# Expert rows gathered 128 at a time with empty slots dropped, store indices copied early, the last loads on two queues

## The chip, the cores and the metric

One core of a Trainium2 chip runs the whole program. The metric is the device time of one execution in microseconds. Kernels are compared by the median of several runs; the profile comes from one execution of its own.

## The reference

The layer takes x of 512 tokens by 1024 features in float32. A mixer block (three gated branches fed by one input projection) is added to x, then a mixture of experts, then comes a last RMSNorm:

```
h = rms_norm(x);  x = x + mixer(h)                       # dense, all tokens
h = rms_norm(x)                                          # 512 x 1024
group  = argmax(h @ w_group)                             # 1 of 4 groups per token
top 2 of the 8 experts of that group, softmax weights * group probability
y[token] = sum over its 2 experts  w * ( silu(h @ w1[e]) * (h @ w3[e]) ) @ w2[e]
out = rms_norm(x + y)
```

Each of 32 experts has w1 and w3 of 1024x512 and w2 of 512x1024, 6 MiB in all, so every execution reads 192 MiB of expert weights. There are 512 x 2 = 1024 assignments of a token to an expert; how many an expert gets is known only when the router has run.

## The kernel before, in words

**Stages.** Until about 660 us TensorE (PE) does the dense mixer. From about 660 to 690 us VectorE (DVE) works out the routing in a chain of short steps, each waiting for the one before (`step`). From about 690 to 1193 us the expert loop runs. Then each token's two results are loaded, weighted, added to x and normalised.

**Items.** An expert's tokens are cut into items of up to 64 slots (`SLOTS`). The routing gives each assignment a position: item times 64 plus a place. `is_q` (which place) and `is_item` (which item, times the row's number) are 0/1-like tables, and 8 matmuls of them (L504) make, for every place and item, the row to fetch: `filled`. An empty slot holds a number past the last row. DVE turns `filled` into `row_x`, the row to read (for an empty slot the last token), and `row_y`, the half rows to write (for an empty slot a spare row behind the real ones). Items run in pairs, s = 0 and 1; the loop has 18 pairs here, which is 36 items.

**One item on PE.** The gathered rows `xg` (token by feature, item 0 of the pair on partitions 0 to 63, item 1 on 64 to 127) are transposed once per pair (`rows_T`, L518), scaled by DVE into `xgT`, and multiplied by w1 and w3 (`up`, L524: 16 products, each of them two instructions in the trace). ScalarE (ACT) and DVE make silu times the other half, PE transposes it (L569), and `down` (L533) multiplies by w2. The outputs of the two halves of the 1024 features lie on partitions 0 to 63 and 64 to 127 of one tile, `ey`, which ACT copies out of PSUM (L771).

**Weights.** SP streams them in expert order into three buffers: `next_expert` loads half of w13 when PE has passed half of `up` of the expert three before, the other half when `up` is done, and w2 when its `down` is done. Each load is 2 MiB and waits in SP's one DMA queue behind those issued earlier.

**POOL in the loop.** For each pair: store item 0, fetch the rows of the pair after next, store item 1. A fetch copies 64 indices (`next_rows`, L887), waits for the copy, and issues an indirect DMA from DRAM `hs` (L880), per item. A store waits until `ey` is copied, copies 64x2 indices (`item_rows`, L913), and issues two indirect DMAs to DRAM `ys` (L904), one per feature half. A table `less`, which DVE works out after the first pair's rows are in, says which items have 32 rows or fewer; for these the DMAs take 32 rows, and 64 otherwise. The first four fetches always take 64.

**End.** When all stores and loads have landed POOL signals `all_stored`; SP then issues 8 loads of 512 KiB, `got`, two per block of 128 tokens (L324), and DVE combines them (L1357), with ACT and DVE for the last norm (L781, L783, L1363, L1365).

Of the kernel before, what the change touches and what calls it, by code (L numbers as in the profile page):

```python
# [19 lines left out]
F32 = mybir.dt.float32  # L20
F32R = mybir.dt.float32r
I32 = mybir.dt.int32
# [5 lines left out]
P = 128  # L28
# [12 lines left out]
RUN = ITEMS + 4  # L41
RING = 3
# [6 lines left out]
WARM = 4  # L49
CREDIT = 2  # L50
# [16 lines left out]
def build(nc, xT, stream, params, wsT, bs, wr, rbias, gfin, w13, w2, consts, out):  # L67
    with ExitStack() as ctx:
# [109 lines left out]
        filled = small_tile("filled", [P, RUN])  # L178
        past = small_tile("past", [P, RUN])
        row_y = small_tile("row_y", [P, RUN, 2], U32)  # L180
        row_x = small_tile("row_x", [P, RUN], U32)
        reach = small_tile("reach", [P, E])
        lessf = small_tile("lessf", [P, RUN])
        less = small_tile("less", [P, RUN], I32)
        item_rows = [small_tile(f"item_rows{s}", [SLOTS, 2], U32) for s in range(2)]
        next_rows = [small_tile(f"next_rows{s}", [SLOTS, 1], U32) for s in range(2)]
# [6 lines left out]
        is_q = at("is_q", [P, 2 * TT, SLOTS], F32, R9)  # L193
        is_item = at("is_item", [P, 2 * TT, RUN], F32, R9 + 4 * KB)
# [14 lines left out]
        ys = nc.dram_tensor("ys", [2 * T + RUN * SLOTS, D], F32, kind="Internal").ap()  # L209
# [3 lines left out]
        def bank(name, shape):  # L213
# [22 lines left out]
            value_scaled""".split()  # L236
# [14 lines left out]
        def _(sp):  # L251
# [70 lines left out]
            for t in range(TT):  # L322
                for k in range(2):
                    sp.dma_start(got[k][t][:, :], ys[k * T + t * P:k * T + (t + 1) * P, :]).then_inc(gathered[t], 16)  # L324
# [7 lines left out]
        def _(pe):  # L332
# [219 lines left out]
            pe.wait_ge(S["xg_ld"], 32)  # L552
            rows_T()
            with pe.Fori(0, pairs) as i:
                for s in range(2):
# [7 lines left out]
                    if s == 1:  # L563

                        pe.wait_ge(S["xg_ld"], i * 32 + 64)
                        rows_T()
# [9 lines left out]
        def _(act):  # L576
# [198 lines left out]
            with act.Fori(1, pairs) as i:  # L775
                for s in range(2):
                    item(s, 2 * i + s, 32 * i)

            for t in range(TT):
# [7 lines left out]
        def _(pool):  # L787
# [88 lines left out]
            def half_empty(n):  # L876
                return pool.value_load(less[0:1, ds(n, 1)], min_val=0, max_val=1) == 1

            def fetch_rows(s, rows):
                nc.gpsimd.indirect_dma_start(  # L880
                    xg[s * SLOTS:s * SLOTS + rows, :], None, hs[:, :],
                    bass.IndirectOffsetOnAxis(ap=next_rows[s][0:rows, :], axis=0),
                    bounds_check=T - 1).then_inc(S["xg_ld"], 16)

            def rows_of(n, s):

                nc.gpsimd.tensor_copy(next_rows[s][:, :], row_x[0:SLOTS, ds(n, 1)]).then_inc(S["x_rows"], 1)  # L887
                pool.wait_ge(S["x_rows"], n + 1)
                pool.sem_inc(S["x_fetch"], 1)

            def fetch_pair(i):

                short = [half_empty(2 * i + s) for s in range(2)]
                pool.wait_ge(S["xgT_ps"], i)
                for s in range(2):
                    rows_of(2 * i + s, s)
                    with pool.If(short[s]):
                        fetch_rows(s, SLOTS // 2)
                    with pool.Else():
                        fetch_rows(s, SLOTS)  # L900

            def store_rows(s, rows):
                for j in range(2):
                    nc.gpsimd.indirect_dma_start(  # L904
                        ys_halves, bass.IndirectOffsetOnAxis(ap=item_rows[s][0:rows, j:j + 1], axis=0),
                        ey[s][j * SLOTS:j * SLOTS + rows, :], None,
                        bounds_check=2 * (2 * T + RUN * SLOTS) - 1).then_inc(y_st[s], 16)

            def store(n, s):

                short = half_empty(n)
                pool.wait_ge(S["y_copied"], n + 1)
                nc.gpsimd.tensor_copy(item_rows[s][:, :], row_y[0:SLOTS, ds(n, 1), :].rearrange("p a j -> p (a j)"))\  # L913
                    .then_inc(S["y_rows"], 1)
                pool.wait_ge(S["y_rows"], n + 1)
                pool.sem_inc(S["y_store"], 1)
                with pool.If(short):
                    store_rows(s, SLOTS // 2)
                with pool.Else():
                    store_rows(s, SLOTS)  # L920

            pool.wait_ge(S["rows_stored"], 16 * TT)
# [4 lines left out]
            for n in range(4):  # L927
                if n == 2:
                    pool.wait_ge(S["xgT_ps"], 1)
                rows_of(n, n % 2)  # L930
                fetch_rows(n % 2, SLOTS)
            pool.wait_ge(S["rows_ready"], 2)
            pool.wait_ge(S["tab_ready"], 1)
            pairs = pool.value_load(tab[0:1, T_N:T_N + 1], min_val=PAIRS_MIN, max_val=ITEMS // 2)
            with pool.Fori(0, pairs) as i:
                store(2 * i, 0)
                fetch_pair(i + 2)
                store(2 * i + 1, 1)
            stored = pool.snap(pairs * 32)
# [502 lines left out]
```

## Time and profile before

| what | value |
|---|---|
| median of 3 runs | 1227.3 us (1226.41 to 1228.67) |
| the profiled execution | 1224.88 us, its span 1223.1 us |
| PE busy | 1093.1 us, 89% of the span |
| DVE / ACT / POOL busy | 457.6 / 286.8 / 462.0 us |
| DMA over the span | 289.20 MB, 236 GB/s in the mean |
| queue q1 (loads and stores issued by SP) | 271.03 MB, 56.5% of 16 engines |
| queue q0 (all that POOL issues) | 17.85 MB, 4.0% of 16 engines |

The span goes from the first to the last instruction; the execution's time is 1.8 us longer. A DMA share of 1.0 in a stretch means that all 16 DMA engines moved data all the time. The granted clock is a share of 2.4 GHz: 0.5 is 1.2 GHz.

### The profile page before, as it was taken

Reading aid. Unit: us, or ns where it says so; the run is one execution under the profiler, and the core shown is the slowest. Engines: PE = TensorE matmul, PEld = TensorE weight load, DVE = VectorE, ACT = ScalarE, POOL = GpSimd, SP = SyncE. Lnnn points to the kernel's source line nnn. Section 1 sums busy time; section 2 is a strip of 40 time slices with the busy share of each in tenths; the row PEclk is TensorE's granted clock in tenths of the full one; section 3 lists DMA queues with packets and bytes.
Section 4 is the critical chain, followed back from the end, with each engine's and each line's share of the span. In section 5 each row is a group of like instructions: output and inputs, shape, how many; then the busy total and the mean of one; then the engine's idle time right before and its main releaser. Section 6 shows DMA issues by size and latency. Waiting matters only on the chain.

```text
span 1223.1 us, 14611 instructions
## 1 busy us (share of the span) xinstructions
PE 1093.1 (89%) x4844; PEld 683.3 (56%) x4845; DVE 457.6 (37%) x705; ACT 286.8 (23%) x362; POOL 462.0 (38%) x460
## 2 busy tenths in 40 slices
PE   7999999999999999999996488888888888888780
PEld 4888888888788888888874233333332333333220
DVE  5999997644465055411214600011000100010005
ACT  5322332223454244322323001011101110010002
POOL 4544566556783455444430222222222222222120
PEclk8999999999999999999998699999999999999895
DMA  6222222222232232232297499999999999999975
GB/s 222 77 96 104 103 103 83 89 103 103 88 118 70 103 143 97 103 106 76 102 392 284 155 389 409 394 401 400 408 391 389 402 409 409 405 412 413 408 283 213
DMA packets 31752, 289.20 MB, mean 236 GB/s; under 512 B 4704, under 2 KB 4848, under 8 KB 12400
## 3 DMA queue, kind: packets, MB, share of 16 engines
q1 hardware_dynamic: 25856, 271.03, 56.5%
q0 software_dynamic: 5872, 17.85, 4.0%
q8 instruction: 14, 0.23, 0.1%
q14 instruction: 10, 0.08, 0.0%
HBM read 278.25 MB, written 10.62 MB: 236 GB/s over the span
## 4 chain that ended last, share of the span: by engine, by line
PE 79%; DVE 6%; DMA 5%; issue 4%; POOL 3%; ACT 3%; SPq 0%; POOLq 0%; DVEq 0%; ACTq 0%
PE mm L524 19%; PE mm L339 15%; PE mm L338 15%; PE mm L340 14%; PE mm L533 11%; DMA ew<-in_w 3%; POOL w_lo L794 2%; PE st L569 1%; DVE eup L1346 1%; DVE eact L1348 1%; ACT esig L764 1%; ACT eactT L766 1%; POOL sqv_sum L836 1%; DMA xt<-in_xT 1%; PE st L456 1%
## 5 line engine op out<-in xcount | busy, mean ns | idle before, releaser
L794 POOL TENSOR_TENSOR w_lo<-w_raw,w_hi 128x512 fp32r<-128x512 f32 x216 | 281.7, 1336 | 241.6 <-ACT w_hi L584 241.6
L524 PE MATMUL mm<-ew,xgT 128*64 128x512 f32 x1152 | 258.9, 602 | 5.7 <-DMA ew<-in_w 3.9
L338 PE MATMUL mm<-h_hi,w_hi 128*128 128x512 f32 x576 | 225.4, 391 | 0.0
L339 PE MATMUL mm<-h_lo,w_hi 128*128 128x512 f32 x576 | 224.3, 389 | 0.0
L340 PE MATMUL mm<-h_hi,w_lo 128*128 128x512 f32 x576 | 224.3, 389 | 0.0
L524 PEld LDWEIGHTS mm<-ew,xgT 128*64 128x64 f32 x1152 | 86.0, 139 | 172.4 <-issue 166.4
L1346 DVE TENSOR_TENSOR eup<-mm,esig 128x256 f32<-128x256 f32 x36 | 15.3, 425 | 440.2 <-ACT esig L764 440.2
L533 PE MATMUL mm<-ew,eactT 128*64 128x512 f32 x576 | 149.4, 666 | 28.6 <-ACT eactT L766 28.6
L1035 DVE SCALAR_TENSOR_TENSOR tr<-zb_pad,par,tr 128x512 f32<-128x512 f32 x232 | 154.8, 746 | 0.0
L584 ACT ACTIVATE w_hi<-w_raw 128x2048 fp32r<-128x2048 f32 x54 | 103.2, 1912 | 115.6 <-PE mm L340 109.2
L338 PEld LDWEIGHTS mm<-h_hi,w_hi 128*128 128x128 f32 x576 | 108.1, 188 | 23.4 <-issue 0.7
L339 PEld LDWEIGHTS mm<-h_lo,w_hi 128*128 128x128 f32 x576 | 108.1, 188 | 23.2 <-issue 0.7
L340 PEld LDWEIGHTS mm<-h_hi,w_lo 128*128 128x128 f32 x576 | 108.1, 188 | 22.7
L533 PEld LDWEIGHTS mm<-ew,eactT 128*64 128x64 f32 x576 | 43.8, 152 | 111.1 <-issue 111.1
L913 POOL COPY item_rows<-row_y 64x2 uint32 x36 | 6.5, 181 | 227.3 <-ACT ey L771 227.3
L904 POOL DMA_INDIRECT ys<-ey,item_rows x72 | 65.2, 906 | 46.8 <-issue 25.8
L764 ACT ACTIVATE esig<-mm 128x256 f32<-128x256 f32 x36 | 13.8, 384 | 254.4 <-PE mm L524 254.4
L771 ACT ACTIVATE ey<-mm 128x512 f32<-128x512 f32 x36 | 21.5, 597 | 166.5 <-PE mm L533 166.5
L880 POOL DMA_INDIRECT xg<-hs,next_rows x40 | 39.4, 985 | 39.4 <-POOL next_rows L887 25.6
L569 PE MATMUL st<-cst,eact 128*128 128x128 f32 x72 | 15.8, 301 | 31.9 <-DVE eact L1348 31.9
L1161 DVE TENSOR_TENSOR sig<-mm,sig 128x512 f32<-128x512 f32 x16 | 11.1, 692 | 87.0 <-PE mm L340 87.0
L887 POOL COPY next_rows<-row_x 64x1 uint32 (+1 forms) x40 | 8.9, 223 | 90.0 <-PE tr L518 82.6
(261 smaller groups left out, 1186.5 us busy)
## 6 DMA issues: line engine op xcount, KB each, us to landing
ew<-in_w SPq DMA_DIRECT2D x96, 2048.0 KB, 24.9
w_raw<-in_stream SPq DMA_DIRECT2D x54, 1024.0 KB, 4.8
got<-ys SPq DMA_DIRECT2D x8, 512.0 KB, 6.8
w_raw<-in_stream SPq DMA_DIRECT2D x4, 512.0 KB, 8.8
xt<-in_xT SPq DMA_DIRECT2D x4, 512.0 KB, 8.6
x1T<-in_xT POOLq DMA_DIRECT2D x1, 2048.0 KB, 10.4
hs<-h SPq DMA_DIRECT2D x4, 512.0 KB, 5.4
out_dram<-x_tok SPq DMA_DIRECT2D x4, 512.0 KB, 2.6
```

The source lines that it names most:

```text
L338: nc.tensor.matmul(acc[:, :], w_hi[s][:, j, k, :], hi[:, k, :], start=(k == 0), stop=False)
L339: nc.tensor.matmul(acc[:, :], w_hi[s][:, j, k, :], lo[:, k, :], start=False, stop=False)
L340: last = nc.tensor.matmul(acc[:, :], w_lo[s][:, j, k, :], hi[:, k, :], start=False, stop=(k == K - 1))
L524: last = nc.tensor.matmul(mm[s][0][j * SLOTS:(j + 1) * SLOTS, :], xgT[:, k, s * SLOTS:(s + 1) * SLOTS], ew13[w][:, k, j, :], start=(k == 0 ...
L533: last = nc.tensor.matmul(mm[s][1][j * SLOTS:(j + 1) * SLOTS, :], eactT[s][:, c % 2, (c // 2) * SLOTS:(c // 2 + 1) * SLOTS], ew2[w][:, c, ...
L569: last = nc.tensor.transpose(st[s][:, c * P:(c + 1) * P], eact[s][:, c * P:(c + 1) * P], ident)
L584: A(w_hi[s][:, :, :, :], w_raw[s][:, :, :, :], ACT.Copy).then_inc(S["w_hi_ready"], 1)
L794: last = TTo(w_lo[s][:, :, at_k, :], w_raw[s][:, :, at_k, :], w_hi[s][:, :, at_k, :].bitcast(F32), ALU.subtract)
L880: nc.gpsimd.indirect_dma_start(xg[s * SLOTS:s * SLOTS + rows, :], None, hs[:, :], bass.IndirectOffsetOnAxis(ap=next_rows[s][0:rows, :], ax ...
L904: nc.gpsimd.indirect_dma_start(ys_halves, bass.IndirectOffsetOnAxis(ap=item_rows[s][0:rows, j:j + 1], axis=0), ey[s][j * SLOTS:j * SLOTS + ...
L1035: STT(conv_acc[s], z, w, conv_acc[s], ALU.mult, ALU.add).then_inc(S["tap_done"], 1)
L1346: TTo(eup[s][:, :], mm[s][0][:, 0:FF // 2], esig[s][:, :], ALU.mult).then_inc(S["eup_ready"], 1)
```

## The change

Positions are now cut by 128 (`RUNS` = 26 pairs) as well as by 64. `is_q` gets 128 columns, so that one set of 8 matmuls gives the 128 rows of a pair, item 0 in the upper and item 1 in the lower half. A second set of 32 matmuls gives, per s, the rows to store on 128 partitions, once per feature half. A pair is fetched by one indirect DMA and an item is stored by one, each with a list of 128 entries; entries past the end (empty slots) are dropped, without an error. `xg` is cleared once beforehand, and `less` is gone. The first two fetches take their indices straight from `row_x`. Indices of both stores of a pair are copied ahead (`store_rows`), the second when the store before it of the same s has landed. PE does two products of constants before it waits for the table and the first rows. ACT issues four of the eight last loads.

```diff
-                last = nc.tensor.matmul(st[1][0:SLOTS, 0:RUN], is_q[:, a, :], is_item[:, a, :],
+                last = nc.tensor.matmul(st[1][:, 0:RUNS], is_q[:, a, :], is_item[:, a, :],
                                         start=(a == 0), stop=(a == 2 * TT - 1))
             last.then_inc(S["rows_ps"], 1)
+            for s in range(2):
+                at_s = slice(s * SLOTS, (s + 1) * SLOTS)
+                for a in range(2 * TT):
+                    for j in range(2):
+                        last = nc.tensor.matmul(mm[1][1][j * SLOTS:(j + 1) * SLOTS, s * RUNS:(s + 1) * RUNS],
+                                                is_q[:, a, at_s], is_item[:, a, :],
+                                                start=(a == 0), stop=(a == 2 * TT - 1))
+            last.then_inc(S["rows_ps"], 1)
+            for _ in range(WARM_ROWS):
+                nc.tensor.matmul(mm[0][1][:, :], ident, cst[:, 0:T], start=True, stop=True)
             pe.wait_ge(S["tab_ready"], 1)
...
-            pe.wait_ge(S["xg_ld"], 32)
+            pe.wait_ge(S["xg_ld"], 16)
             rows_T()
...
+            act.wait_ge(S["all_stored"], 1)
+            for t in range(TT):
+                act.dma_start(got[1][t][:, :], ys[T + t * P:T + (t + 1) * P, :]).then_inc(gathered[t], 16)
...
+            def fetch_rows(rows):
                 nc.gpsimd.indirect_dma_start(
+                    xg[:, :], None, hs[:, :], bass.IndirectOffsetOnAxis(ap=rows, axis=0),
+                    bounds_check=T - 1, oob_is_err=False).then_inc(S["xg_ld"], 16)
+            def fetch_pair(i):
+                pool.wait_ge(S["xgT_ps"], i)
+                nc.gpsimd.tensor_copy(next_rows[:, :], row_x[:, ds(i, 1)]).then_inc(S["x_rows"], 1)
+                pool.wait_ge(S["x_rows"], i - 1)
                 pool.sem_inc(S["x_fetch"], 1)
+                fetch_rows(next_rows[:, :])
+            def store_rows(i, s, stored):
+                if stored is not None:
+                    pool.wait_ge(y_st[s], stored)
+                nc.gpsimd.tensor_copy(item_rows[s][:, :], row_y[:, s, ds(i, 1)]).then_inc(S["y_rows"], 1)
+            def store(i, s):
+                n = 2 * i + s
+                pool.wait_ge(S["y_rows"], n + 1)
                 pool.wait_ge(S["y_copied"], n + 1)
                 pool.sem_inc(S["y_store"], 1)
+                nc.gpsimd.indirect_dma_start(
+                    ys_halves, bass.IndirectOffsetOnAxis(ap=item_rows[s][:, :], axis=0), ey[s][:, :], None,
+                    bounds_check=4 * T - 1, oob_is_err=False).then_inc(y_st[s], 16)
+            nc.gpsimd.memset(xg[:, :], 0.0).then_inc(S["xg_clear"], 1)
...
+            fetch_rows(row_x[:, 0:1])
+            pool.wait_ge(S["xgT_ps"], 1)
+            fetch_rows(row_x[:, 1:2])
...
+            store_rows(0, 0, None)
+            store_rows(0, 1, None)
+            store(0, 0)
+            fetch_pair(0 + 2)
+            store(0, 1)
+            with pool.Fori(1, pairs) as i:
+                store_rows(i, 0, 16 * i)
+                store_rows(i, 1, 16 * i)
+                store(i, 0)
                 fetch_pair(i + 2)
+                store(i, 1)
...
-            V.memset(lessf[:, ITEMS:], 1.0).then_inc(S["preset_done"], 1)
-            dve.wait_ge(S["preset_done"], 5)
+            for part, s in ((slice(0, SLOTS), 0), (slice(SLOTS, P), 1)):
+                TS(to_128[:, part], cst[:, C_Q:C_Q + SLOTS], float(s * SLOTS), None, ALU.add).then_inc(S["preset_done"], 1)
+                slots = cst[part, C_SLOT:C_SLOT + RUN].rearrange("p (i s) -> p s i", s=2)
+                V.tensor_copy(slot_of[part, :], slots[:, s, :]).then_inc(S["preset_done"], 1)
+                TS(half_of[part, :, :], slots, 2.0, float(s), ALU.mult, ALU.add).then_inc(S["preset_done"], 1)
+            dve.wait_ge(S["preset_done"], 10)
...
-            step(TTo(is_q[:, :, :], over(cst[:, C_Q:C_Q + SLOTS], [P, 8, SLOTS], 1), over(q8, [P, 8, SLOTS], 2),
+            step(TTo(is_q[:, :, :], over(to_128[:, :], [P, 8, P], 1), over(q8, [P, 8, P], 2),
                      ALU.is_equal))
...
-            step(TTo(past[part, :], past[part, :], filled[part, :], ALU.add))
-            step(TS(row_x[part, :], past[part, :], float(T - 1), None, ALU.min))
+            step(TTo(row_x[:, :], past[:, :], filled[:, :], ALU.add))
             dve.sem_inc(S["rows_ready"], 1)
-            for j in range(2):
-                step(TS(row_y[part, :, j], filled[part, :], 2.0, float(j), ALU.mult, ALU.add))
...
             dve.sem_inc(S["tab_ready"], 1)
+            dve.wait_ge(S["rows_ps"], 2)
+            step(STT(row_y[:, :, :].rearrange("p s i -> p (s i)"), mm[1][1][:, 0:2 * RUNS], 2.0,
+                     half_of[:, :, :].rearrange("p s i -> p (s i)"), ALU.mult, ALU.add))
+            dve.sem_inc(S["rows_ready"], 1)
```

## Rows read from the trace of the kernel before

**Rows 1.** Stretches in us: length, busy time per engine, PE clock, DMA share, GB/s.

```profile
0.00:612.00 612.00, 601.89 (x2650) 492.43 (x2652) 353.90 (x488) 212.84 (x218) 330.58 (x263) 0.99 0.29 104
698.00:1178.00 480.00, 417.17 (x1866) 145.98 (x1864) 50.05 (x104) 47.19 (x104) 107.69 (x170) 0.95 1.01 402
```

**Rows 2.** Who waited for whom, PE, 680 to 1200 us: total, times, longest.

```profile
PE mm L524 <- DMA ew<-in_w: 3.9, 2, 3.5
```

**Rows 3.** PE in order of time, 1140 to 1193 us: start, length, instruction.

```profile
1147.69 10.02 PE L524 MATMUL mm<-ew,xgT 128*64 128x512 f32 x32 [3.50 <-DMA ew<-in_w]
1157.64 1.09 PE L518 MATMUL tr<-cst,xg 128*128 128x128 f32 x8
1164.02 7.04 PE L524 MATMUL mm<-ew,xgT 128*64 128x512 f32 x32
1179.20 7.09 PE L524 MATMUL mm<-ew,xgT 128*64 128x512 f32 x32 [0.36 <-DMA ew<-in_w]
```

**Rows 4.** DMA queues from 698 to 1178 us: packets, MB, share of 16 engines.

```profile
q0 software_dynamic: 4608, 12.20, 7.1%
```

**Rows 5.** All engines in order of time, 660 to 701 us.

```profile
661.53 0.18 DVE L1230 RECIPROCAL small<-small 128x4 f32<-128x4 f32 x1 [0.62 <-ACT small L741]
664.01 0.29 DVE L1242 TENSOR_TENSOR elog<-lg,ghot 128x128 f32<-128x128 f32 x1
672.64 0.58 POOL L923 DMA_DIRECT2D gfin_sb<-in_gfin  x1 [39.82 <-DMA hs<-h]
676.73 0.69 DVE L1281 TENSOR_TENSOR is_q<-cst,pq 128x512 f32<-128x512 f32 x1
677.54 1.95 PE L504 MATMUL st<-is_item,is_q 128*64 128x52 f32 x16 [7.01 <-DVEq L1283]
680.29 0.18 DVE L1293 TENSOR_SCALAR row_x<-past 64x52 uint32<-64x52 f32 x1
685.87 0.19 DVE L1311 TENSOR_SCALAR tab<-buff 128x48 int32<-128x48 f32 x1
687.55 1.97 PE L518 MATMUL tr<-cst,xg 128*128 128x128 f32 x8 [8.07 <-DMA xg<-hs,next_rows]
700.91 0.38 ACT L764 ACTIVATE esig<-mm 128x256 f32<-128x256 f32 x1 [29.70 <-PE mm L524]
```

**Rows 6.** The chain of waits, 680 to 692 us: start, length, what.

```profile
680.95 0.80 issue
683.85 3.66 DMA xg<-hs,next_rows
691.38 8.62 PE mm L524 x27
```

**Rows 7.** Stretches around the rise of PE's clock, columns as in rows 1.

```profile
677.50:679.60 2.10, 1.95 (x16) 1.78 (x16) 1.76 (x2) 0.00 (x0) 0.00 (x0) 0.50 0.19 78
691.30:696.20 4.90, 4.82 (x12) 1.52 (x14) 3.90 (x4) 0.00 (x0) 2.77 (x3) 0.50 0.26 75
696.20:701.00 4.80, 4.67 (x22) 1.29 (x18) 0.00 (x0) 0.09 (x1) 0.00 (x0) 1.00 0.59 201
```

**Rows 8.** The chain of waits, 1192 to 1205 us.

```profile
1193.35 0.05 POOLq L913
1193.88 0.54 issue
1195.87 2.26 DMA ys<-ey,item_rows
1198.60 0.33 SPq L324
1198.98 4.59 DMA got<-ys
1203.68 1.30 DVE x_tok L1357
```

**Rows 9.** DMA from 683.2 to 688 us in 40 slices: busy tenths of 16 engines.

```profile
DMA  0093947796651000000366898842210000000000
```

More of the change, by code:

```diff
@@ L41 @@
 RUN = ITEMS + 4
+RUNS = RUN // 2
 RING = 3
@@ L49 @@
 WARM = 4
+WARM_ROWS = 2
 CREDIT = 2
@@ L177, in build @@
         value = small_tile("value", [P, 2, TT])
[L178 to L186, printed above, removed]
+        filled = small_tile("filled", [P, RUNS])
+        past = small_tile("past", [P, RUNS])
+        row_y = small_tile("row_y", [P, 2, RUNS], U32)
+        row_x = small_tile("row_x", [P, RUNS], U32)
+        item_rows = [small_tile(f"item_rows{s}", [P, 1], U32) for s in range(2)]
+        next_rows = small_tile("next_rows", [P, 1], U32)
+        to_128 = small_tile("to_128", [P, P])
+        slot_of = small_tile("slot_of", [P, RUNS])
+        half_of = small_tile("half_of", [P, 2, RUNS])
         itemf = small_tile("itemf", [P, ITEMS])
@@ L322, in _ @@
             for t in range(TT):
-                for k in range(2):
-                    sp.dma_start(got[k][t][:, :], ys[k * T + t * P:k * T + (t + 1) * P, :]).then_inc(gathered[t], 16)
+                sp.dma_start(got[0][t][:, :], ys[t * P:(t + 1) * P, :]).then_inc(gathered[t], 16)
             for t in range(TT):
@@ L924, in _ @@
             pool.wait_ge(S["rows_ready"], 1)
[L927 to L932, printed above, removed]
+            fetch_rows(row_x[:, 0:1])
+            pool.wait_ge(S["xgT_ps"], 1)
+            fetch_rows(row_x[:, 1:2])
             pool.wait_ge(S["tab_ready"], 1)
             pairs = pool.value_load(tab[0:1, T_N:T_N + 1], min_val=PAIRS_MIN, max_val=ITEMS // 2)
-            with pool.Fori(0, pairs) as i:
-                store(2 * i, 0)
+            pool.wait_ge(S["rows_ready"], 2)
+            store_rows(0, 0, None)
[7 more added lines that the diff above has]
+                store(i, 0)
                 fetch_pair(i + 2)
-                store(2 * i + 1, 1)
-            stored = pool.snap(pairs * 32)
-            loaded = pool.snap(pairs * 32 + 64)
+                store(i, 1)
+            stored = pool.snap(pairs * 16)
+            loaded = pool.snap(pairs * 16 + 32)
             for s in range(2):
@@ L1287, in _ @@
             dve.wait_ge(S["rows_ps"], 1)
-            part = slice(0, SLOTS)
-            step(TTo(filled[part, :], st[1][part, 0:RUN], cst[part, C_SLOT:C_SLOT + RUN], ALU.add))
-            step(TS(past[part, :], filled[part, :], float(T), -float(T), ALU.is_ge, ALU.mult))
-            step(TTo(past[part, :], past[part, :], filled[part, :], ALU.add))
-            step(TS(row_x[part, :], past[part, :], float(T - 1), None, ALU.min))
+            step(TTo(filled[:, :], st[1][:, 0:RUNS], slot_of[:, :], ALU.add))
+            step(TS(past[:, :], filled[:, :], float(T), -float(T), ALU.is_ge, ALU.mult))
+            step(TTo(row_x[:, :], past[:, :], filled[:, :], ALU.add))
             dve.sem_inc(S["rows_ready"], 1)
-            for j in range(2):
-                step(TS(row_y[part, :, j], filled[part, :], 2.0, float(j), ALU.mult, ALU.add))
             step(V.tensor_reduce(itemf[:, :], owner, AX.X, ALU.add))
```

65 lines of the change are left out of this document (13 added, 52 removed).

## The prediction

> **What bounds the kernel now.** I read the stretches first: until 612 us PE is busy 98% of the time at full clock, and the change touches nothing there [rows 1]. The expert loop is different. From 698 to 1178 us the DMA share is 1.01 and PE is busy 87%: two limits close together. The waits decide between them: in the whole loop PE waits for expert weights only 3.9 us, in two places [rows 2]. In order of time these are 3.50 us before the item at 1147.69 and 0.36 us before the last one at 1179.20 [rows 3]. So PE's own chain sets the time almost to the end, and the DMA stream, which never pauses, is caught up only by the last items. A faster DMA stream alone can give those 3.9 us, and the slow clock behind the first wait (10.02 us for an item's products where 7.04 is usual [rows 3]: 3.0 us); more it cannot give, because then PE is the bound. A slower one costs its full amount at the end.
>
> Before and after the loop nothing overlaps: a chain DVE, PE, POOL, DMA, PE from 661 to 691 us [rows 5, 6], and one of ACT, POOL, DMA, SP, DMA, DVE from 1193 us [rows 8].
>
> **Front, to the list of rows.** DVE gets six small operations for one memset ahead of the reciprocal at 661.53. I take 0.2 us each, between the 0.18 and 0.29 of operations of 52 and 128 elements [rows 5]; DVE is idle for 0.62 us before the reciprocal, so 1.2 us there move it by +0.6 (bounds 0 and +0.9). The two mark steps and two `is_item` steps halve from some 410 elements: 512 take 0.69 us and 128 take 0.29, so 0.58 becomes 0.38, four times -0.2. `is_q` doubles, from 0.69 us at 512 to 1.30, the price of 1024 elements at L1357 [rows 8]: +0.6. Together -0.2. The 16 instructions at L504 take 1.95 us with 64 weight columns; with 128 the nearest row is L518 at the same 0.50 clock, 8 in 1.97 [rows 5, 7], which would be 3.9. Fewer moving columns help, so I take 3.2: +1.25 (0 to +2). Three steps to `row_x` instead of four: -0.2. Sum +1.45.
>
> **Front, the gather.** Before, `row_x` ends at 680.47 and the second gather lands at 687.51, 7.0 us later, with two copies and two issues between. After, no copy: some 0.15 us of semaphores, 0.80 of issue and 3.66 from start to landing [rows 6], 4.6. That is -2.4 (to -1.4 if a list of 128 takes 1 us longer). The rows land at about 687.5 + 1.45 - 2.4 = 686.55.
>
> **Front, PE.** The wait is not simply shortened, because PE now has work queued ahead of `rows_T`: 32 store products (64 instructions) and 2 products of 512 columns (4 instructions). They begin at about 677.54 + 0.6 - 0.2 + 3.2 = 681.1. At L504's spacing of 1.95/16 = 0.122 us the 64 take 7.8 us, at half 3.9. A 512-column instruction takes 0.43 us at full clock (a pair side by side in 7.04/16 = 0.44 [rows 3]), so the last four 1.7 or 3.4. PE is free between 686.7 and 692.3. From 691.3 the clock rose after 4.9 us of dense work [rows 7]; counted from the start of the first products, 677.9, that is 682.8: 14 instructions at 0.122, 50 at 0.061 to 0.1 and 1.7 for the constants give 687.6 to 689.5. I take 688.5: now PE, not the gather, is late. `tab_ready` comes with the last table step, before at 686.06 [rows 5], now at most 1.45 later, and has to be read by PE: about 687.5, no bound at 688.5 but the floor of any gain. Then `rows_T` at full clock 1.09 instead of 1.97 us [rows 3, 5], the gap with the scaling as now 1.86 (689.52 to 691.38 [rows 6]), and the first products 7.0 instead of the 9.5 from 691.38 to 700.91 [rows 5], since the clock is up. 688.5 + 1.1 + 1.9 + 7.0 = 698.5 against 700.9: **-2.4 us** (bounds -3.4, with PE free at 687.5, and +4.8, with PE free at 692.3, transposes of 2.0 and first products of 9.5). The weight stream starts when half of these products are done, so it moves by the same amount and PE and DMA keep their distance.
>
> **The loop.** Per pair POOL issues one gather for two and two stores for four. That is off PE's chain; the copy of the second index list now waits for the store before it, but the next item's products end some 15 us later (1164.02 to 1179.20 [rows 3]), and nothing is queued behind the wait but the next store and the fetch for the pair after next. PE, ACT and DVE do the same per item. What changes is the traffic. POOL's queue moves 12.20 MB in 7.1% of 480 us, 34 us of all 16 engines [rows 4]. Only 1024 rows are real, which is 4.19 MB fetched and 4.19 MB stored; about 8.1 MB fall into this stretch. At 12.20 MB in 34 us the 4.1 MB saved are 11.4 us of DMA if they come off all engines alike, three times what PE waits. The gain is then capped by PE: 3.9 us of wait, up to 6.9 with the slow item. I take the wait alone, **-3.9 us**, since the mean clock of 0.95 in the loop [rows 1] tells of drops that no wait of 3.9 us explains, and one may fall there anyway. Bounds: -6.9, and on the other side the rivals below.
>
> **The end.** From the copied `ey` (1193.35) to the landed store (1198.13) are 4.8 us: copy, two issues, landing [rows 8]. Now: no copy, one issue (0.54) and 2.26 to landing, 3.1 with 0.3 for semaphores: -1.7 (-2.2 to -0.5 if the longer list takes longer). DVE starts when the first two loads are in; the second is issued 0.38 us after the first [rows 8], and two queues save that: -0.4 (0 to -1). From DVE's start it is DVE's own pace, unchanged. Together **-2.1 us**. Clearing `xg` falls into the 39.8 us in which POOL is idle before 672.64 [rows 5] and costs nothing; without that cover it would stand before the first gather.
>
> **Sum.** -2.4 - 3.9 - 2.1 = -8.4: the profiled execution, 1224.9, becomes 1216.5. The median of the runs lies 2.4 us higher, so 1218.9.
>
> **Rivals.** (1) *The rows pile up on few DMA engines: slower.* One 64-row list kept up to 0.9 of the engines busy in a slice [rows 9], so a list is dealt over all 16. Before, a short item's list had 32 entries and was dealt evenly. Now a list always has 128 entries and the filled ones stand at the start of each half. If each engine takes 8 neighbouring entries, engines 0 and 8 take the first 8 places of every item. With the counts that the reference's routing gives (36 items, five of them with under 8 rows) the fullest engine carries 1.05 MB in the stretch, against 12.20/16 = 0.76 before. 0.29 MB at 12.20/16 MB in 34 us is 13 us, less about 2 for the completions of half as many DMAs; every weight load needs all engines, so the loop ends 11 us later. It decides as soon as the loss exceeds the front's and the end's 4.5. 1224.9 + 11 - 4.5 = 1231.4, on the median's scale 1233.8. For it: nothing in the trace forbids it. Against it: some other dealing is as likely.
>
> (2) *The relief misses the fullest engine.* If each engine takes four neighbouring entries of one half, and four more 32 places on, the first groups of four carry 0.755 MB, as much as now. Only the completions are saved, about 2 us of the 3.5 us wait: -2 instead of -3.9, 1218.4, on the median's scale 1220.8. The Trainium skill, DMA: Bandwidth & Descriptors, The descriptor swizzle, states just this dealing for a transfer to 128 partitions; by that rule it would be this case, and no run here shows it for an indirect list.
>
> (3) *PE's side products come at the low clock.* Front +4.8 instead of -2.4, the rest as forecast: 1223.7 for the profiled execution, 1226.1 on the median's scale. For it: PE stands idle for 7 us before L504 [rows 5], where the clock is 0.50 [rows 7]; narrow products may not raise it. Against it: the products are dense.
>
> (4) *Entries past the end are moved all the same.* Twenty gathers of 128 x 4 KB and 36 stores of 128 x 2 KB are 19.9 MB instead of about 13.9: +6 MB, +17 us in the stream, 1224.9 + 17 - 4.5 = 1237.4, 1239.8 on the median's scale. Against it: `xg` is cleared once, which has a purpose only if such rows keep their content.
>
> **How the numbers follow.** Forecast 0.36, (1) 0.17, (2) 0.28, (3) 0.12, (4) 0.04, 0.03 for what I have not thought of. No change is within 0.2%, 2.5 us, about what the runs can tell. Faster: the forecast, (2), and a little of (3), 0.66; same: most of (3), 0.11; slower: (1), (4), the rest of (3) and the unknown, 0.23. The range goes from 1213, with the best bounds of the front, the loop and the end (-3.4 - 6.9 - 3.2, and the 2.4 added, is 1213.8), to 1231, which holds (3) and the milder half of (1). The forecast's own range, with (2), is 1214 to 1223.
>
> **What would show it.** Forecast: no wait on weights above 1 us before an item, POOL's queue near 8 MB in the loop, `rows_T` at 688 to 689 at clock 1.0, the stores' last landing about 3 us after `ey`. (1): waits on weights in the last ten items that grow, DMA share below 1.0 while loads are outstanding. (2): a wait of 1 to 2 us at the late item. (3): clock 0.50 until after 695 us. (4): POOL's queue near 18 MB. I am wrong in the mechanism if PE's chain in the loop itself becomes longer, item by item.

## The result, and the profile after

The kernel after takes 1212.4 us in the median (four runs, 1209.95 to 1213.07), the kernel before, run beside it, 1227.0: ratio 0.9875 (0.9858 to 0.9893), 14.6 us less. The forecast was 1218.9 with a range from 1213: the sign was right, the size too small. The profiled execution took 1212.92 us, its span 1211.0 instead of 1223.1, 12.1 less. The 12.1 can be placed.

**Front: -1.6 us.** PE in order of time, after (start, length, instruction; before in [rows 5]):

```profile
677.94 3.62 PE L505 MATMUL st<-is_item,is_q 128*128 128x26 f32 x16 [6.67 <-DVEq L1293]
681.48 3.62 PE L512 MATMUL mm<-is_item,is_q 128*64 128x26 f32 x64
685.04 3.78 PE L519 MATMUL mm<-cst 128*128 128x512 f32 x4
688.66 1.82 PE L529 MATMUL tr<-cst,xg 128*128 128x128 f32 x8
692.19 7.09 PE L535 MATMUL mm<-ew,xgT 128*64 128x512 f32 x32 [1.70 <-DVE xgT L1336]
```

Stretches of the same time (length, busy time of PE, weight load, DVE, ACT and POOL, clock, DMA share, GB/s), as [rows 7]:

```profile
682.00:688.00 6.00, 6.00 (x64) 4.15 (x60) 5.18 (x15) 0.00 (x0) 1.06 (x1) 0.50 0.06 14
688.00:697.00 9.00, 7.30 (x33) 3.31 (x34) 1.87 (x6) 0.00 (x0) 1.32 (x3) 0.88 0.07 16
```

The first products end at 699.28 instead of 700.86. They run at full clock (7.09 us instead of 9.48), but the clock rose late. PE was busy throughout 682 to 688 us at 0.50, in the narrow products and then in the wide ones of L519; from 688.80 to 690.20 us it is still 0.50, from 690.25 on 1.00. So it rose only in the transposes, behind the wide products.

**Loop: -8.7 us**, from the end of the first item's `up` to the start of the last one's: 478.3 us before [rows 3, 5], 469.6 after. PE's waits in the loop (who for whom: total, times, longest) and its last items, after:

```profile
PE st L580 <- DVE eact L1350: 31.5, 35, 1.4
PE mm L544 <- ACT eactT L777: 27.8, 35, 1.0
```

```profile
1155.98 7.04 PE L535 MATMUL mm<-ew,xgT 128*64 128x512 f32 x32
1168.92 7.04 PE L535 MATMUL mm<-ew,xgT 128*64 128x512 f32 x32
```

No line for weights is left where 3.9 us stood [rows 2], and the item of 10.02 us [rows 3] is gone: 3.9 + 3.0. The other 1.7 is one long `down` fewer: 10 of 36 take over 5 us instead of 3.65, before 11. POOL's queue, 698 to 1178 us (packets, MB, share), against [rows 4]:

```profile
q0 software_dynamic: 5248, 8.08, 4.5%
```

**End: -1.8 us.** The chain of waits after (start, length, what), against [rows 8]:

```profile
1183.84 2.38 DMA ys<-ey,item_rows
...
1186.70 4.83 DMA got<-ys
...
1191.63 1.29 DVE x_tok L1359
```

From the copied `ey` (1183.10) the store has landed 3.1 us later instead of 4.8; the last loads take about as long as before.

The remaining 2.5 us or so between 12.1 and 14.6 are not in these two profiles: before was profiled in an execution 2.1 us faster than that session's median, after in one 0.5 us slower than its own.

### The profile page after: what moved, and what is told of

The parts are those of the page before. It is cut to its first block, busy times and chain, and to the rows that moved or that the text cites. A ratio compares the mean times of both kernels' runs of the same rounds, so it can differ in the third digit from the quotient of the medians.

```text
span 1211.0 us, 14190 instructions
## 1 busy us (share of the span) xinstructions
PE 1095.0 (90%) x4912; PEld 689.2 (57%) x4913; DVE 453.7 (37%) x702; ACT 286.8 (24%) x362; POOL 409.0 (34%) x382
## 4 chain that ended last, share of the span: by engine, by line
PE 82%; DVE 6%; issue 4%; POOL 3%; ACT 3%; DMA 1%; SPq 0%; POOLq 0%; DVEq 0%; ACTq 0%
PE mm L535 20%; PE mm L340 15%; PE mm L339 15%; PE mm L341 15%; PE mm L544 12%; POOL w_lo L808 2%; PE st L580 1%; DVE eup L1348 1%; DVE eact L1350 1%; ACT esig L775 1%; ACT eactT L777 1%; POOL sqv_sum L850 1%; DMA xt<-in_xT 1%; PE st L457 1%; DVE x_tok L1359 1%
## 5 line engine op out<-in xcount | busy, mean ns | idle before, releaser
L535 PE MATMUL mm<-ew,xgT 128*64 128x512 f32 x1152 | 253.5, 592 | 1.7 <-DVE xgT L1336 1.7
L917 POOL DMA_INDIRECT ys<-ey,item_rows x36 | 36.0, 999 | 193.6 <-ACT ey L782 111.7
L909 POOL COPY item_rows<-row_y 128x1 uint32 (+1 forms) x36 | 6.9, 193 | 119.1 <-DMA ys<-ey,item_rows 119.0
L1167 DVE TENSOR_TENSOR sig<-mm,sig 128x512 f32<-128x512 f32 x16 | 11.1, 692 | 86.6 <-PE mm L341 86.6
L580 PEld LDWEIGHTS st<-cst,eact 128*128 128x128 f32 x72 | 7.2, 141 | 52.0 <-DVE eact L1350 52.0
L900 POOL COPY next_rows<-row_x 128x1 uint32 (+1 forms) x18 | 3.3, 183 | 99.0 <-PE tr L529 99.0
```

What stands on the lines that cost most here:

```text
L535: last = nc.tensor.matmul(mm[s][0][j * SLOTS:(j + 1) * SLOTS, :], xgT[:, k, s * SLOTS:(s + 1) * SLOTS], ew13[w][:, k, j, :], start=(k == 0 ...
L580: last = nc.tensor.transpose(st[s][:, c * P:(c + 1) * P], eact[s][:, c * P:(c + 1) * P], ident)
L917: nc.gpsimd.indirect_dma_start(ys_halves, bass.IndirectOffsetOnAxis(ap=item_rows[s][:, :], axis=0), ey[s][:, :], None, bounds_check=4 * T ...
```

## Experiments

All times are medians; "loop" is the stretch defined above, in each profiled execution.

| kernel | us | ratio to before (95%) | loop us | PE waits for weights | long `down` |
|---|---|---|---|---|---|
| before, profiled | | | 478.3 | 3.9 us, 2 times | 11 |
| bf_again | 1227.8 | 1.0001 (0.9984 to 1.0019) | 484.2 | 10.5, 5 | 11 |
| bf_spread | 1227.8 | 1.0003 (0.9994 to 1.0012) | 481.8 | 8.1, 4 | 10 |
| bf_drop_store | 1227.6 | 0.9999 (0.9987 to 1.0011) | 481.6 | 7.9, 4 | 10 |
| bf_drop_fetch | 1220.8 | 0.9945 (0.9932 to 0.9959) | 476.1 | 4.3, 3 | 11 |
| bf_one_gather | 1215.7 | 0.991 (0.9895 to 0.9925) | 471.3 | none | 11 |
| after | 1212.4 | 0.9875 (0.9858 to 0.9893) | 469.6 | none | 10 |
| af_same_row | 1212.2 | 0.9878 (0.9863 to 0.9893) | 469.8 | none | 10 |
| af_two_gathers | 1216.1 | 0.9917 (0.9902 to 0.9931) | 474.0 | 2.2, 2 | 10 |
| af_two_stores | 1212.7 | 0.9883 (0.9866 to 0.99) | 469.6 | none | 10 |
| af_no_warm | 1214.6 | 0.989 (0.9874 to 0.9906) | 471.3 | none | 11 |
| af_early_warm | 1211.3 | 0.9874 (0.985 to 0.9898) | 469.6 | none | 10 |
| af_one_queue | 1211.9 | 0.9877 (0.9857 to 0.9897) | 469.7 | none | 10 |
| af_fill | 1195.9 | 0.9741 (0.9722 to 0.9759) | 453.3 | none | 0 |
| af_both | 1196.2 | 0.9747 (0.9727 to 0.9767) | 453.2 | none | 0 |

**What slowed the weights' stream: bytes, left-out rows, or the kind of list.** First the parts one by one, on the kernel before.

bf_spread: empty slots fetch different rows instead of all the last one.

```diff
-            step(TS(row_x[part, :], past[part, :], float(T - 1), None, ALU.min))
+            step(V.tensor_copy(row_x[part, :], past[part, :]))
+            step(TS(row_x[part, :], row_x[part, :], T - 1, None, ALU.bitwise_and))
```

> The kernel before, with one change: an empty slot fetches a row of its own (its slot number modulo 512) instead of the last token's row. As many bytes move as before. Theory A (many reads of the one row slow the whole stream): the dips to 200-330 GB/s after each gather vanish, weights run near 420 GB/s while busy instead of 402, PE no longer waits for weights, the time falls by 5 to 9 us against the kernel before. Theory B (only the bytes of empty rows count): nothing moves, within 1.5 us, the wait of some 3.5 us near the end stays.

No difference: the repeated row is not it.

bf_drop_store and bf_drop_fetch: the stores, or the fetches, leave entries past the end out; lists stay at 64 or 32.

```diff
-                        bounds_check=2 * (2 * T + RUN * SLOTS) - 1).then_inc(y_st[s], 16)
+                        bounds_check=4 * T - 1, oob_is_err=False).then_inc(y_st[s], 16)
```

```diff
-                    bounds_check=T - 1).then_inc(S["xg_ld"], 16)
+                    bounds_check=T - 1, oob_is_err=False).then_inc(S["xg_ld"], 16)
...
-            step(TTo(past[part, :], past[part, :], filled[part, :], ALU.add))
-            step(TS(row_x[part, :], past[part, :], float(T - 1), None, ALU.min))
+            step(TTo(row_x[part, :], past[part, :], filled[part, :], ALU.add))
```

> The kernel before, with empty slots dropped in the stores alone; the fetches still read the last row for empty slots. Theory A: the dips after gathers stay, weights stay near 402 to 408 GB/s; 2.2 MB less gives at most 6 us of stream: 2 to 5 us faster. Theory B: 2.2 MB less, 6 us less of stream, so the wait goes: 4 to 7 us faster.

> The kernel before, with empty slots dropped in the fetches alone (lists of 64 or 32 entries as before, xg cleared once, stores unchanged). Theory A: as bf_spread, 5 to 9 us faster, since the repeated row is gone. Theory B: 2.8 MB less in the loop, 7 us less of stream, so the wait of 3.9 us goes: 4 to 7 us faster. The two differ in the weights' rate: about 420 GB/s by A, 402 by B.

The stores' bytes are worth nothing, the fetches', in lists of 64, 6.6 us of the 14.6.

af_same_row: the kernel after, but empty slots fetch the last row, so all 128 entries move.

```diff
-            step(TTo(row_x[:, :], past[:, :], filled[:, :], ALU.add))
+            step(TTo(past[:, :], past[:, :], filled[:, :], ALU.add))
+            step(TS(row_x[:, :], past[:, :], float(T - 1), None, ALU.min))
```

> The changed kernel, with the fetches' empty slots reading the last token's row again instead of being dropped (gathers of 128 entries all move: some 2560 rows instead of 1024). Stores still drop. Theory A: the dips come back and deeper than before, weights at 390 to 405 GB/s, PE waits for weights by 4 us or more near the end: 5 to 15 us slower than the changed kernel, near the kernel before. Theory B: 6.3 MB more than the changed kernel are 16 us of stream, of which the changed kernel had more than 10 us of slack: 0 to 5 us slower than the changed kernel.

The time of after, though POOL's queue moves 13.01 MB from 698 to 1178 us, more than the 12.20 of before [rows 4]. So fewer bytes are not what after gains by, and the next runs changed the lists.

bf_one_gather: the kernel before with one list of 128 for a pair, in which all entries move.

```diff
+            def fetch_rows():
                 nc.gpsimd.indirect_dma_start(
...
+                    xg[:, :], None, hs[:, :],
+                    bass.IndirectOffsetOnAxis(ap=next_pair[:, :], axis=0),
                     bounds_check=T - 1).then_inc(S["xg_ld"], 16)
...
+                for s in range(2):
+                    rows_of(2 * i + s, s)
+                pool.wait_ge(S["x_rows"], 2 * i + 2)
                 pool.sem_inc(S["x_fetch"], 1)
...
+                fetch_rows()
```

> The kernel before with one change: a pair of items is fetched by one list of 128 entries onto 128 partitions instead of two lists of 64 (or 32) entries onto 64 partitions each; the empty slots still read the last row, so all 128 rows move and the bytes of the fetches rise. Stores, front and end stay as before. Theory (the shape of the list): what took the expert weights' stream down to 130 to 330 GB/s for some 4 us after each pair of fetches in the kernel before is the fetch onto 64 partitions; with one list of 128 entries the dips go, PE's waits for weights (3.9 us in the profiled execution) and the loop's slow item (about 3 us) go, and the time is 6 to 8 us below before: ratio 0.993 to 0.995. Rival (the bytes, or the rows that are left out): more bytes move than before, so the dips stay and the time is that of before or above, ratio 1.000 to 1.004.

af_two_gathers and af_two_stores: the kernel after with two lists of 64 in place of one of 128, for the fetches from the third pair on, and for the stores.

```diff
-                fetch_rows(next_rows[:, :])
+                for s in range(2):
+                    nc.gpsimd.indirect_dma_start(
+                        xg[s * SLOTS:(s + 1) * SLOTS, :], None, hs[:, :],
+                        bass.IndirectOffsetOnAxis(ap=next_rows[s][:, :], axis=0),
+                        bounds_check=T - 1, oob_is_err=False).then_inc(S["xg_ld"], 16)
```

```diff
-                    ys_halves, bass.IndirectOffsetOnAxis(ap=item_rows[s][:, :], axis=0), ey[s][:, :], None,
...
+                for j in range(2):
+                    nc.gpsimd.indirect_dma_start(
+                        ys_halves, bass.IndirectOffsetOnAxis(ap=item_rows[s][j][:, :], axis=0),
+                        ey[s][j * SLOTS:(j + 1) * SLOTS, :], None,
```

> The kernel after with one change: from the third pair on, a pair is fetched by two lists of 64 entries onto 64 partitions each instead of one list of 128; entries past the end are still left out, so the bytes are those of after. Theory (the shape of the list): the dips of the weights' stream come back after each pair of fetches, less deep than in the kernel before since fewer rows move, PE waits for weights again for some us, and the time is 3 to 6 us above after (1215 to 1218, ratio to before 0.990 to 0.993). Rival (bytes and left-out rows): no dips, no waits, the time of after, ratio 0.9875.

> The kernel after with one change: an item's rows are stored by two lists of 64 entries instead of one list of 128; entries past the end are still left out. Theory (it is the fetches that slow the weights' stream): the loop is that of after with no wait for weights; only the end changes, where the second store of the last item is issued behind the first: by the prediction's term for the store the time is 1.7 us above after, about 1214.1, ratio 0.989. Rival (any list of 64 entries, stores too, slows the stream): dips and waits for weights as in the kernel before, 3 us or more above that, 1217 and more.

bf_one_gather alone brings 11.0 of the 14.6 us, more than its theory said; af_two_gathers gives some 4 of them back; af_two_stores costs nothing in the loop and 1.2 us at the end of its profile (the last store lands 4.3 us after `ey`), of which 0.3 show in the median. The stream shows it: GB/s from 702 to 900 us in 40 slices, first the kernel before, then bf_one_gather, after, af_two_gathers.

```profile
GB/s 434 321 404 400 338 435 427 419 435 357 372 439 424 427 434 324 320 431 424 430 372 320 423 440 417 434 321 348 429 430 430 397 352 436 434 424 422 315 386 432
```

```profile
GB/s 437 285 430 425 416 411 424 437 437 429 415 447 430 404 424 433 434 424 437 437 399 429 434 437 429 425 434 431 424 424 444 420 403 454 424 417 420 444 437 427
```

```profile
GB/s 430 309 429 423 430 424 434 425 427 425 425 424 429 424 426 425 430 434 420 422 425 423 427 433 434 425 427 431 420 424 427 420 429 430 430 410 206 265 430 364
```

```profile
GB/s 374 377 429 386 416 430 422 433 374 405 428 440 420 430 324 321 418 422 442 404 325 425 430 417 432 362 332 440 427 424 413 351 439 427 430 420 312 430 421 427
```

Lists of 64 leave a dip to about 320 after each pair of fetches, lists of 128 none but at the start (the dip near the end of the third line is a stream with little left to do, share 0.5 to 0.7). And the engines do not pause in a dip; a stretch of the kernel before:

```profile
748.00:754.00 6.00, 6.00 (x32) 2.11 (x30) 0.00 (x0) 0.60 (x1) 1.99 (x3) 1.00 1.00 325
```

Share 1.00, 325 GB/s: packets take longer, the weights' own too. Their queue moves 1.69 MB in 86.3% of the 16 engines' time here and 2.57 MB in 100.4% from 757 to 763 us, 20 against 27 GB/s per busy engine. In all these kernels the number of lists and the partitions that one reaches (64 or 128) change together; the next run takes one list at a time. The Trainium skill, SBUF — State Buffer, Door 1: The DMA port swizzle, states that 64 partitions reach only half of the 16 ports; the same page, under Can I just issue two DMAs to hit both halves?, states that two transfers on the two halves serialize. The fetches agree with that (the dips here, and the rates per engine in af_probe below); the stores, read from 64 partitions, show no such cost here.

af_probe: at the end of after, five fetches of 8 rows of 32 KB.

```diff
+            filled_at = [(0, ((0, 8),)), (1, ((0, 4), (32, 36))), (2, ((0, 2), (32, 34), (64, 66), (96, 98))),
+                         (3, ((0, 8),)), (4, ((0, 4), (32, 36)))]
...
+                size = P if c < 3 else SLOTS
+                nc.gpsimd.indirect_dma_start(
+                    room[0:size, :], None, big, bass.IndirectOffsetOnAxis(ap=probe[0:size, c:c + 1], axis=0),
```

> The kernel after, and at its end, one after the other with nothing else moving, five fetches of 8 rows of 32 KB by a list whose other entries are left out: by a list of 128 with the filled entries at 0 to 7, at 0 to 3 and 32 to 35, and at 0, 1, 32, 33, 64, 65, 96, 97; by a list of 64 with the filled ones at 0 to 7, and at 0 to 3 and 32 to 35. Only the five landing times are read, the time of the run is not compared. 16 engines moved about 400 GB/s of the stream together, so one engine moves about 25 GB/s. Theory (neighbouring entries of a list go to one engine, 8 of a list of 128 and 4 of a list of 64): 256 KB on one engine take about 10.5 us (first list), on two about 5.2 (second and fourth), on four about 2.6 (third and fifth), each with some 2 us of fixed cost. Rival (rows are cut up or dealt out over all engines in either kind of list): all five land in about the same time, 0.7 us of moving and the fixed cost. Second rival (the engine follows from the partition, not from the place in the list): the list of 64 at 0 to 7 takes as long as the list of 128 at 0 to 7.

From issue to landing the five took 12.7, 13.9, 8.3, 7.8 and 12.1 us; the first two shared the engines with the kernel's last loads and stores. POOL waiting for the first four:

```profile
1205.00 1.10 POOL L972 DMA_INDIRECT ew<-in_w,probe  x1 [12.39 <-DMA ew<-in_w,probe]
1219.68 0.99 POOL L972 DMA_INDIRECT ew<-in_w,probe  x1 [13.58 <-DMA ew<-in_w,probe]
1228.74 0.96 POOL L972 DMA_INDIRECT ew<-in_w,probe  x1 [8.06 <-DMA ew<-in_w,probe]
1237.28 0.94 POOL L972 DMA_INDIRECT ew<-in_w,probe  x1 [7.58 <-DMA ew<-in_w,probe]
```

POOL's queue, with the same 0.26 MB each time, in five stretches that begin at about the issues (1191, 1205, 1219.7, 1228.7 and 1237.3 us, the last to 1255; packets, MB, share of 16 engines):

```profile
q0 software_dynamic: 144, 0.26, 5.5%
q0 software_dynamic: 144, 0.26, 4.8%
q0 software_dynamic: 144, 0.26, 8.8%
q0 software_dynamic: 80, 0.26, 14.6%
q0 software_dynamic: 80, 0.26, 6.8%
```

Share times 16 times the length of the stretch is the time that the packets kept engines busy: 12.3, 11.3 and 12.7 us with the lists of 128, 20.1 and 19.3 us with the lists of 64, though nothing else moved then. From the first of its rows to the last, a fetch took 6.5, 11.1, 6.2, 5.2 and 9.7 us, with 1.9, 0.9, 1.9, 3.8 and 2.0 engines busy in the mean. In a list of 128, places 0 to 3 with 32 to 35 thus share one engine, and 4 to 7 are on another: the dealing of rival (2). In a list of 64 the same places keep twice as many engines busy, each at 13 to 14 GB/s instead of 21 to 25, so the rows land no sooner. The theory's order did not come, since it is the places that set the time: eight of one such group 9.7 to 11.1 us, four each of two groups 5.2 to 6.5, in either kind of list. The first rival falls with that. The second one's times nearly came (6.5 and 5.2 us for places 0 to 7, the first of them disturbed), its reason did not, since the engines differ.

One list of 64 alone, with nothing beside it, has this half rate; two are not needed. That it is also what slows the weights' packets in the loop fits the dips, but is not shown: no run fetched a pair by two lists that each reach all 128 partitions.

**Why before's median lies above its profile.** bf_again is the kernel before, unchanged.

> The kernel before, unchanged, for another profiled execution. The one profiled first took 1224.88 us, the lowest of its runs, and PE waited 3.9 us for weights in the loop. Theory (the length of the waits for weights is what makes one execution of the kernel before slower than another): an execution at 1226 to 1230 shows waits of 6 to 9 us, as the two variants at 1227.6 and 1227.8 did (7.9 and 8.1 us), and the difference of its time to 1224.88 is that of the waits and of the items of 8.8 to 10 us. Rival (front, end or clock make the difference): waits of about 4 us at any time.

Its profiled execution took 1231.69 us, 6.8 more than the first one, with 10.5 us of waits instead of 3.9, 6.6 more (and items of 8.41 and 8.78 us in place of one of 10.02). The profiled executions of bf_spread and bf_drop_store, with 8.1 and 7.9 us of waits, took 1230.66 and 1228.35 us; the expectation pairs these waits with the runs' medians instead. So the waits for weights make most of the difference between executions. That they also make the 2.4 us from the first profile to the median follows from this; no execution near the median was profiled.

**The front.** af_no_warm and af_early_warm:

```diff
-WARM_ROWS = 2
+WARM_ROWS = 0
```

```diff
+            for _ in range(4):
+                nc.tensor.matmul(mm[0][1][:, :], ident, cst[:, 0:T], start=True, stop=True)
             pe.wait_ge(S["found_ready"], 1)
```

> The kernel after without its two products of 512 columns on constants ahead of the first rows (3.78 us in the profiled execution of after, 685.04 to 688.8, behind the gather's landing). Theory (they give the first products their clock): the transposes start about 1.2 us earlier, when the table is ready, but the first products run at the low clock as in the kernel before, 9.2 to 9.5 us instead of 7.09: 1 to 1.5 us above after, 1213.4 to 1213.9. Rival (they only hold the transposes up): 1.2 us below after, 1211.2.

> The kernel after with one addition: four products of 512 columns on constants while PE waits for the lists' factors (it stood idle from 671.3 to 677.9 in the profiled execution of after, and the 16 and 64 narrow products behind it then ran at clock 0.50, 3.62 us each). Theory (wide products raise the clock, narrow ones run at what was granted): the narrow ones run at 1.0, 1.81 us each, the first gather goes out about 1.8 us earlier, the transposes of the first rows start about 686 instead of 688.66 and take 1.09 instead of 1.82 us; 2.5 to 3.5 us below after: about 1209. Rival (the four run at 0.50 to their end, 1.9 us each, and hold the narrow ones up to 678.9): no gain, 1212 to 1213.

Without the products on constants the first products take 9.66 us, and the median is 2.2 us higher (the intervals of the two ratios overlap). The transposes start at 688.01 instead of 688.66, but the 0.65 us between lie upstream (the router's logits are transposed at 660.54 instead of 661.19), so they gain nothing. Their start has another cause, in the chain of waits of af_no_warm (start, length, what):

```profile
686.56 0.20 DVE tab L1317
...
686.82 1.19 issue
688.01 1.95 PE tr L529 x8
```

The table's last step ends at 686.76, and 1.25 us later PE, which had been free since 684.4, has read it and starts. In after, the table (687.40 + 1.26) and PE's own queue come to the same 688.66. With the early products the front of the profiled execution is 3.2 us shorter:

```profile
670.11 4.82 PE L504 MATMUL mm<-cst 128*128 128x512 f32 x8
676.99 1.97 PE L507 MATMUL st<-is_item,is_q 128*128 128x26 f32 x16 [2.06 <-DVEq L1295]
678.88 3.23 PE L514 MATMUL mm<-is_item,is_q 128*64 128x26 f32 x64
```

`up` ends at 696.04 instead of 699.28 (of this 0.95 lies upstream, since the router's products start at 668.99 instead of 669.94). But the median is that of after (runs from 1208.19 to 1216.39), so the gain is not shown. The clock fell again during the 64 narrow products (1.00 from 678.88 to 679.38 us, 0.50 from 679.40 to 682.10). A likely reason for the spread is that what it is when the rows come varies: 1.00 here, 0.50 for the first products of af_both below.

**The end.** af_one_queue:

```diff
-                sp.dma_start(got[0][t][:, :], ys[t * P:(t + 1) * P, :]).then_inc(gathered[t], 16)
+                for k in range(2):
+                    sp.dma_start(got[k][t][:, :], ys[k * T + t * P:k * T + (t + 1) * P, :]).then_inc(gathered[t], 16)
```

> The kernel after with all eight final loads issued by SP, as in the kernel before, instead of four by SP and four by ScalarE. By the prediction's term the two queues bring 0.4 us (0.2 to 0.7): 1212.8. Rival (the loads are bound by what the engines move, not by their issue): no difference, 1212.4.

No difference. The chain of waits shows why, first two loads on one queue:

```profile
1185.62 0.33 SPq L326
...
1186.00 4.49 DMA got<-ys
```

From 1185.62 to 1190.49 are 4.87 us; two queues took 4.83.

**The clock in the loop.** The 10 long `down` products of after all stand in the first item of a pair, where nothing fills PE's two gaps. af_fill puts products there, into a tile that `down` overwrites:

```diff
+                    for _ in range(0 if s else 2):
+                        nc.tensor.matmul(mm[s][1][:, 0:2 * P], ident, cst[:, 0:2 * P], start=True, stop=True)
                     pe.wait_ge(S["eact_ready"], n + 1)
...
+                    for _ in range(0 if s else 1):
+                        nc.tensor.matmul(mm[s][1][:, 0:2 * P], ident, cst[:, 0:2 * P], start=True, stop=True)
                     pe.wait_ge(S["eactT_ready"], n + 1)
```

> The kernel after with one addition: in the first item of each pair PE fills its two gaps with products of 256 columns on constants, two while it waits for eact (gap of 1.40 us) and one while it waits for eactT, written to a tile that the item's second products overwrite. In the profiled execution of after 10 of the 35 second products take 5.09 to 5.35 us instead of 3.65, all in the first item of a pair (in the second one the transposes of the next rows fill the gap). Theory (the clock falls in these items since PE stands idle in their two gaps): the 10 long ones go, about 16 us of PE's time; the weights' stream, which ended 4 us before the last first products in after, then becomes the bound and PE waits for weights, so 6 to 14 us are left: 1198 to 1206. Rival (the drops have another cause, or the fillers hold up the transposes): the long ones stay and the time is 1212 to 1216.

1195.9 us, 16.5 below after. `down` by shape (busy, mean ns, idle before), 700 to 1160 us, first after, then af_fill:

```profile
L544 PE MATMUL mm<-ew,eactT 128*64 128x512 f32 x560 | 144.3, 662 | 27.8 <-ACT eactT L777 27.8
```

```profile
L544 PE MATMUL mm<-ew,eactT 128*64 128x512 f32 x560 | 127.9, 598 | 20.1 <-ACT eactT L781 19.8
```

All long ones are gone: 144.3 - 127.9 = 16.4. PE's clock is 1.00 in the mean from 698 to 1150 us (before 0.95 in the loop [rows 1]). The stream, expected to become the bound, did not: in the same stretch it moves 418 GB/s at share 0.99 and PE waits for no weights.

af_both is af_fill and af_early_warm together.

> The kernel after with both additions: the products on constants in the two gaps of each pair's first item, and four products of 512 columns on constants ahead of the lists' narrow products. Theory (the two gains add up, as far as the first is steady): the fillers alone brought 1195.9; the early products took 2.3 us off the front of the profiled execution, though nothing off the median: 1193.5 to 1196. Rival (the sooner PE starts, the longer it waits for weights): 1196 or more, and waits for weights in the loop.

1196.2: nothing added. In its profile the early products did raise the clock, yet from 689.9 to 695 us it is 0.50 again and the first `up` takes 10.01 us, after PE had stood idle for 1.62 us before the transposes and 1.71 behind them.

## Why the prediction was off

- **Which limit decides.** Right: the waits, not the share of busy time, told that PE sets the loop and that a faster stream gives only the waits. No run with 128-lists waits for weights.
- **The loop's term, -3.9 us: mis-sized, the step that failed.** It measured -8.7 us between the two profiles, beyond its bound of -6.9. The profile of before showed 6.9 us (3.9 of wait and the 3.0 of the slow item), and all of it went; the choice of "the wait alone" was wrong, and one long `down` fell away with it. And the wait of 3.9 was read from an execution faster than any of the three beside it. Other executions, two of them of variants, wait 8 to 10.5 us, which most likely is the 2.4 us to the median; the prediction added these as a constant to a kernel that no longer waits. 1218.9 - 2.4 - 3.0 - 1.7 = 1211.8, and with the 0.8 and 0.3 that the front and the end below gave less than forecast 1212.9, near the 1212.4.
- **Why the stream got faster: wrong reason.** The prediction worked with bytes (4.1 MB, 11.4 us). Dropping them from lists of 64 gave 6.6 us, moving more of them by a list of 128 gave 11.0; for the same bytes a list of 64 kept the engines busy 1.6 to 1.7 times as long (af_probe). The sign was in the trace: the stream of the kernel before dips at share 1.00.
- **Front, -2.4: measured -1.6, of it +0.7 ahead of the change.** The router's logits are transposed at 661.19 us instead of 660.50, so the change itself gave 2.3. But the steps differ. The six operations are hidden but for 0.07 (the prediction: +0.6); L505 takes 3.62 us for 3.2. The clock was expected up at 682.8, counted over narrow products; it rose at 690.2, behind the wide ones. At 0.50 the 64 took 3.62 us, less than the 4.8 to 6.7 priced from L504's 0.122 us each and half of it, the four wide ones 3.78 for 1.7, the transposes 1.82 for 1.1. The read of the table, 1.25 us, was named and not added: with it the floor is 688.66, not 687.5. That the transposes began at the forecast 688.5 is errors that cancel.
- **End, -2.1: measured -1.8.** The store's 1.7 is there; the 0.4 for two queues is not.
- **Rivals.** (1) falls: places 0 to 7 of a list of 128 keep two engines busy (1.9 in af_probe), and the loop became shorter. (2) has the dealing right for lists of 128: 0.9 engine for places 0 to 3 with 32 to 35. The rule of the Trainium skill, DMA: Bandwidth & Descriptors, The descriptor swizzle, agrees with these numbers. Its price fails, since it too was counted in bytes of the fullest engine, and its 2 us for completions stands on no row. (3) was right that narrow products leave the clock at 0.50, wrong on the price, as it was up before the first products; without the wide ones (af_no_warm) they take 9.66 us. (4) falls: POOL's queue carried 8.08 MB, and where all fetched rows do move (af_same_row) they cost nothing.

## What to carry to other kernels

Before a wait is priced from one profile, look how far the runs spread: if it is the waits that vary, their mean belongs to the change. A DMA share of 1.0 with fewer GB/s was here a stretch in which transfers disturbed each other; look for what was issued just before, and for its shape before its bytes. Where PE sets the pace, compare the lengths of equal products: 10 long ones in a list of 36 were worth more than the whole change.

## What the runs showed of the hardware

- A fetch by one list of 128 entries, all moved, disturbs the stream less than two of 64 with fewer bytes: no dip against dips to about 320 GB/s.
- Rows fetched onto 64 partitions by a list of 64, with nothing else moving, kept engines busy for 19 to 20 us per 0.26 MB, against 11 to 13 us by a list of 128: twice as many engines at about half the rate. In a dip of the loop the weights' packets slowed too, to 20 from 27 GB/s per busy engine; that the one causes the other was not tested.
- 64 products of 26 columns, back to back, left the clock at 0.50 (3.62 us). Where it stood at 1.0 ahead of them, it fell 0.5 us after their start (3.23 us in af_early_warm) or 0.2 us behind their end, in the wide ones that follow (2.05 us in af_both); PE had also been idle for 2.06 and 1.20 us a little earlier.
- Gaps of 1.40 and 0.6 to 1.0 us around a transpose cost a `down` 1.7 us in 10 of 18 pairs; three products of 256 columns in the gaps ended that.
- Two queues brought the first loads no sooner than one (4.83 and 4.87 us).
